# Placing the two column halves of a down-projection step around the up projection in an expert layer

**Profiler page.** One profiled execution on the slowest core, in us unless ns is written; L12 is line 12 of the kernel. 1 busy time (PEld: TensorE's weight loads), 2 busy tenths in 40 slices (PEclk: granted clock), 3 DMA queues, 4 the chain that ended last, 5 costly groups with the idle time before them and its releaser, 6 DMA issues.

```text
span 3014.8 us, 50621 instructions
## 1 busy us (share of the span) xinstructions
PE 2956.1 (98%) x19610; PEld 2730.2 (91%) x19610; DVE 2307.9 (77%) x3555; ACT 1913.4 (63%) x3129; POOL 199.2 (7%) x191
## 2 busy tenths in 40 slices
PE   6999999997999999999999999999999999999998
PEld 5888876787999999999999999999999999999997
DVE  5789938558787778787878787787778787878776
ACT  6154568544666666667676667666666666676664
POOL 0000000001010101010101010110101010101000
PEclk9999999998999999999999999999999999999999
DMA  9421267336676757585857676766767575858573
GB/s 344 152 81 60 63 226 258 134 119 252 259 257 238 272 215 296 210 310 200 302 222 286 241 280 228 274 253 254 271 225 287 213 288 205 314 211 300 220 271 102
DMA packets 140946, 692.87 MB, mean 230 GB/s; under 512 B 11040, under 2 KB 48432, under 8 KB 116912
## 3 DMA queue, kind: packets, MB, share of 16 engines
q1 hardware_dynamic: 131680, 663.55, 58.4%
q0 software_dynamic: 8128, 25.17, 3.8%
q10 hardware_dynamic: 912, 1.00, 0.2%
HBM read 650.35 MB, written 39.34 MB: 229 GB/s over the span
## 4 chain that ended last, share of the span: by engine, by line
PE 76%; DVE 1%; DMA 0%; ACT 0%; issue 0%; POOL 0%; POOLq 0%; ACTq 0%; DVEq 0%
PE psG L1919 35%; PE psG L1921 15%; PE psY L1956 5%; PE psY L1958 5%; PE psY L1959 5%; PE psY L1957 5%; PE psY L1939 4%; PE psY L1932 1%; PE psY L1856 0%; DMA xg<-xhat_d,iall 0%; DVE vals L1369 0%; DVE idxu L1372 0%; DVE affT L1375 0%; ACT xst L2136 0%; POOL out L2009 0%
## 5 line engine op out<-in xcount | busy, mean ns | idle before, releaser
L1919 PE MATMUL psG<-xe,w_gu_hi_part 128*128 128x384 f32 x5632 | 1610.8, 349 | 0.2 <-DVE xe L2275 0.2
L1921 PE MATMUL psG<-xe,w_gu_lo_part 128*128 128x192 f32 x5632 | 1385.5, 246 | 0.0
L1921 PEld LDWEIGHTS psG<-xe,w_gu_lo_part 128*128 128x128 f32 x5632 | 1080.4, 192 | 8.5
L1919 PEld LDWEIGHTS psG<-xe,w_gu_hi_part 128*128 128x128 f32 x5632 | 1064.4, 189 | 11.6 <-DVE xe L2275 0.6
L2190 DVE TENSOR_TENSOR w_gu_lo_part<-raw_gu,w_gu_hi_part 128x1024 fp32r<-128x1024 f32 x704 | 858.4, 1221 | 114.1 <-ACT w_gu_hi_part L2068 112.0
L2068 ACT ACTIVATE w_gu_hi_part<-raw_gu 128x1024 fp32r<-128x1024 f32 x704 | 734.5, 1046 | 10.3 <-DMA raw_gu<-in_w_gu 10.3
L2096 ACT ACTIVATE low<-psG 128x384 f32<-128x384 f32 x352 | 172.6, 490 | 549.7 <-PE psG L1921 549.7
L2225 DVE TENSOR_TENSOR gu<-psG,low 128x384 f32<-128x384 f32 x352 | 195.7, 556 | 349.2 <-ACT low L2096 349.2
L2195 DVE TENSOR_TENSOR w_dn_lo_part<-raw_dn,w_dn_hi_part 128x1024 fp32r<-128x1024 f32 x352 | 430.9, 1224 | 1.6 <-ACT w_dn_hi_part L2079 1.3
L2079 ACT ACTIVATE w_dn_hi_part<-raw_dn 128x1024 fp32r<-128x1024 f32 x352 | 367.2, 1043 | 0.4 <-PE psY L1959 0.4
L1939 PE MATMUL psY<-w_dn_lo_part,hs 128*64 128x256 f32 x1216 | 331.5, 273 | 0.0
(11 more groups left out here) (232 smaller groups left out, 3222.9 us busy)
## 6 DMA issues: line engine op xcount, KB each, us to landing
raw_gu<-in_w_gu SPq DMA_DIRECT2D x176, 2048.0 KB, 8.0
raw_dn<-in_w_down SPq DMA_DIRECT2D x176, 1024.0 KB, 9.3
shared<-in_ada_w SPq DMA_DIRECT2D x8, 2048.0 KB, 9.1
w_raw<-in_w_in SPq DMA_DIRECT2D x20, 512.0 KB, 5.4
bias<-in_bias SPq DMA_DIRECT2D x6, 1536.0 KB, 14.3
shared<-in_ada_pairs SPq DMA_DIRECT2D x4, 2048.0 KB, 16.6
qk_d<-shared SPq DMA_DIRECT2D x8, 768.0 KB, 4.0
qk<-qk_d SPq DMA_DIRECT2D x8, 768.0 KB, 6.7
```

Source lines behind the costliest of these rows:

```text
L1919: pe.matmul(bank[:, 0:2 * CAP], wh, xe[:, :, k, :, :].rearrange("p b s a -> p s a b"), start=(k == 0), stop=False, skip_group_check=True)
L1921: mm = pe.matmul(bank[:, 0:CAP], wl, xe[:, :, k, 0, :].rearrange("p b a -> p a b"), start=False, stop=(k == KD - 1), skip_group_check=True)
```

**Starting point.**

| | before |
|---|---|
| median of the runs | 3015.37 us |
| the profiled execution's own time | 3016.57 us |
| its span | 3014.8 us |
| granted TensorE clock, mean | 0.994 |
| TensorE matmuls busy | 2956.1 us (98%) |
| VectorE busy | 2307.9 us (77%) |
| ScalarE busy | 1913.4 us (63%) |
| TensorE idle before L1919, all experts | 0.2 us |
| TensorE idle before L1956 | 0.0 us |

**Reference program.**

```python
g, idx = lax.top_k(aff.T, cap)            # cap = 64 (prompt) or 128 (sample)
xe = hf[idx]                              # 16 experts, D_MODEL = 1024
hid = jax.nn.silu(jnp.einsum('ecd,edf->ecf', xe, w_gate)) * jnp.einsum('ecd,edf->ecf', xe, w_up)
ye = jnp.einsum('ecf,efd->ecd', hid, w_down) * g[..., None].astype(h.dtype)   # D_EXPERT = 2816
y = jnp.zeros((n, D), h.dtype).at[idx.reshape(-1)].add(ye.reshape(-1, D))
```

**Modification.** The down step of two steps ago is cut at its two column halves. From step 2 to step 19 of each expert the first half (four matmuls, banks 0 and 2) now stands between the gate and the up matmuls, and the second half (banks 1 and 3) stands where the whole step stood. The waits for the low weights, for the hidden values and, at down step 0, for `y_scaled` go with the first half. The number and shapes of the matmuls stay.

```diff
--- before.py
+++ after.py
@@ -1900,7 +1900,7 @@
                 pe.wait_ge(merged, 10)
                 fill(3)
 
-                def gate_up(e, i, first, last, ahead=None):
+                def gate_up(e, i, first, last, ahead=None, between=None):
 
                     a = i % 2
                     n = e * FT + i
@@ -1910,6 +1910,8 @@
                         pe.wait_ge(gu_sum, n - 1)
                     parts = PARTS if first and i == 0 else 1
                     for part, m in itertools.product(range(parts), range(2)):
+                        if between is not None and m == 1:
+                            down(e, between, first, ahead is not None, (0,))
                         if parts == PARTS and m == 0:
                             pe.wait_ge(x_lo, part + 1)
                         pe.wait_ge(gu_lo, 2 * n + m + 1)
@@ -1939,19 +1941,19 @@
                     return pe.matmul(psY[0:CAP_P, 2 + h, half * 256:(half + 1) * 256], hs[:, i % HS, P:CAP], cols,
                                      start=False, stop=False, skip_group_check=True)
 
-                def down(e, i, first, ahead):
+                def down(e, i, first, ahead, halves=(0, 1)):
                     n = e * FT + i
-                    if not ahead:
+                    if halves[0] == 0:
                         pe.wait_ge(dn_lo, n + 1)
                         pe.wait_ge(hid_lo, n + 1)
-                    if i == 0:
+                    if i == 0 and halves[0] == 0:
                         if first:
                             pe.wait_ge(merged, 7)
                         else:
                             pe.wait_ge(y_scaled, 4 * e)
                     st, en = i == 0, i == FT - 1
                     s_hi, pp, s_lo = (hs[:, i % HS, at * P:(at + 1) * P] for at in range(3))
-                    for h in range(2):
+                    for h in halves:
                         wh, wl = (paired(w[:, i % DS, h * 512:(h + 1) * 512]) for w in (d_hi, d_lo))
                         pe.matmul(psY[:, h, :], s_hi, wh, start=st, stop=False)
                         pe.matmul(psY[:, h, :], s_hi, wl, start=False, stop=False)
@@ -1959,17 +1961,18 @@
                         mm = pe.matmul(psY[:, 2 + h, :], pp, wh, start=st, stop=en, skip_group_check=True)
                         if not ahead:
                             mm = small_down(i, h, en)
-                    mm.then_inc(dn_done, 1)
+                    if halves[-1] == 1:
+                        mm.then_inc(dn_done, 1)
 
                 def expert(e, first, last):
                     for i in range(FT - 2):
 
                         ahead = i - BEHIND if i > BEHIND else None
-                        gate_up(e, i, first, last, ahead)
+                        gate_up(e, i, first, last, ahead, i - BEHIND if i >= BEHIND else None)
                         if i == 0 and not first:
                             down(e - 1, FT - 1, e == 1, False)
                         if i >= BEHIND:
-                            down(e, i - BEHIND, first, ahead is not None)
+                            down(e, i - BEHIND, first, ahead is not None, (1,))
 
                     gate_up(e, FT - 2, first, last, FT - 2 - BEHIND)
                     gate_up(e, FT - 1, first, last, FT - 1 - BEHIND)
```

**Effect.** Change in run time: +0.58%.

The changed kernel takes 3032.93 us (median of four runs, 3032.37 to 3033.69) against 3015.11 us before (four runs, 3014.23 to 3015.53): a ratio of 1.0058, 95% interval 1.0046 to 1.0070, or 17.8 us more.

The account below looks back on a forecast made before the run. TensorE, never idle at the projections, was taken to bound the expert stage. Matmul distances summed to zero; fifteen experts at 1.1 us (0.97 wait, about 0.1 restart) gave 16 us. The forecast was 3032 us, range 3025 to 3037.

Parts of the forecast that it names:

- Nothing but a wait or a distance between matmuls can move the time: Expert stage: TensorE is never idle at the projections and every matmul stays, so only new waits or changed distances count.
- The distances between matmuls cancel: Each of 288 steps: 0.03 us saved at up's first pair, 0.03 lost at first down matmul; zero within some 3 us.
- The length of the wait: Down step 0, fifteen experts: TensorE stands still 0.97 us for `y_out`, plus about 0.1 us for restarting with unhidden weight load.
- The other waits keep their room: Down step 0's other waits, such as low down weights ready at 1447.95, were claimed to cost nothing after the move.
- The way to the other side: No restarts or 0.03 us losses, 9 us saved at up's first pair, half the wait gone: about 3014 us.

**Why the prediction was right.**

The forecast was 3032 us, from a sum of 16 us on top of 3015.4; that makes 3031.4, so the forecast stands 0.6 above its own sum. Measured were 3032.9 us, 17.8 us above the 3015.1 of before. The main cause of the loss is that down step 0 of each expert after the first, once its first half stands between gate and up, reaches its wait for `y_scaled` before VectorE has ended the last operation of `y_out` (VectorE's reading out of `psY`) for the previous expert: fifteen waits, each costing 1.16 us, 17.4 us in all. By then VectorE has already read `psY`, which the down step overwrites: its last read ended at 1453.19 + 1.21 = 1454.40 us and TensorE was ready at 1454.74. What TensorE waits for is only the scaling of `yp` behind that read. With down step 0 alone put back whole behind up the kernel took 3015.3 us; with down step 0 alone dealt (its first half between gate and up) and the other seventeen put back, 3032.6; with the whole change and a wait for the last reader of `psY` only, 3016.0. The same looser wait in the kernel before left its time unchanged (3014.8 us beside 3015.1).

**Nothing but a wait or a distance between matmuls can move the time.** Right. TensorE runs without idle time through the experts and has none later in which to recover, so each stall went into the time in full: from the first `y_out` to the last, with fifteen stalls between them, the traces show 2140.3 us instead of 2123.0.

**The distances between matmuls cancel.** Right. The prediction set 0.03 us saved at up's first pair against 0.03 us lost at the first down matmul. After the change these took 0.16 instead of 0.19 us and 0.24 instead of 0.22, a step stayed at 6.44 us, and with 17 of the 18 dealt steps of each expert kept the kernel took 3015.3 us, the time of before within 0.1%. Why the distances are what they are was not tested. In the Trainium skill, "TensorE: Matmul & The Clock Gate", section "LDWEIGHTS (loading the stationary operand)", a load takes its columns divided by 1.2, in ns, which makes 107 ns for 128 columns. The durations that the profile before lists for loads are longer, and come near the rule only in what a column adds: the mean is 192 ns for 128 columns and 136 for 64, so 56 ns for 64 columns, where the rule gives 53.

```profile
L1921 PEld LDWEIGHTS psG<-xe,w_gu_lo_part 128*128 128x128 f32 x5632 | 1080.4, 192 | 8.5
L1939 PEld LDWEIGHTS psY<-w_dn_lo_part,hs 128*64 128x64 f32 x1216 | 165.4, 136 | 0.0
```

The distances would fit a load of 107 ns: a 192-column matmul gives the next one its start after 0.08 us, about 0.03 short of that, and about 0.03 shows up in the start after next, as 0.19 instead of 0.16 and as 0.24 instead of 0.22. That the load is the reason stays an inference.

**The length of the wait.** Right in its first term, low in its second. The prediction took 0.97 us from the time at which TensorE would be ready to the end of `y_out`'s last operation. After the change TensorE was ready at 1454.66 + 0.08 = 1454.74 us and that operation ended at 1454.43 + 1.28 = 1455.71: 0.97 us. For the restart the prediction estimated 0.1 us; it was 0.19: 0.15 from the operation's end to the first down matmul at 1455.86, and 0.04 because the matmul behind it came 0.29 instead of 0.25 us later. Fifteen times 0.09 is 1.35 us, most of the 1.8 us by which the sum of 16 fell short.

**The other waits keep their room.** Missed, though small. It was argued from the low down weights of step 0 in a middle expert, which were ready at 1447.95 us for a down step that started at 1453.05: 5.1 us of room. Expert 0 had less. The two engines there before the change:

```profile
739.76 1.22 DVE L2195 TENSOR_TENSOR w_dn_lo_part<-raw_dn,w_dn_hi_part 128x1024 fp32r<-128x1024 f32 x1
```

```profile
742.76 0.41 PE L1956 MATMUL psY<-w_dn_hi_part,hs 128*128 128x512 f32 x1
```

That is 742.76 - 740.98 = 1.78 us of room for a step that moved 2.2 us forward. After the change TensorE had to wait there:

```profile
736.11 0.36 DVE L2235 TENSOR_TENSOR hid<-sl,gu 128x192 f32<-128x192 f32 x1 [0.52 <-ACT sl L2105]
736.99 1.23 DVE L2193 TENSOR_TENSOR w_gu_lo_part<-raw_gu,w_gu_hi_part 128x1024 fp32r<-128x1024 f32 x1 [0.52 <-ACT w_gu_hi_part L2071]
...
738.47 1.22 DVE L2198 TENSOR_TENSOR w_dn_lo_part<-raw_dn,w_dn_hi_part 128x1024 fp32r<-128x1024 f32 x1
```

```profile
739.19 0.25 PE L1923 MATMUL psG<-xe,w_gu_lo_part 128*128 128x192 f32 x1
739.75 0.48 PE L1958 MATMUL psY<-w_dn_hi_part,hs 128*128 128x512 f32 x1 [0.31 <-DVE w_dn_lo_part L2198]
740.07 0.38 PE L1959 MATMUL psY<-w_dn_lo_part,hs 128*128 128x512 f32 x1
```

Two things set expert 0 apart, and no run takes them singly. In a middle expert the last down step of the previous one, about 2.2 us of TensorE's time, stands between steps 0 and 1, and expert 0 has none; and in expert 0 VectorE waits twice for 0.52 us on ScalarE ahead of these weights, which it doesn't in the middle expert read here. The wait costs 0.56 - 0.08 = 0.48 us and 0.07 in the next distance, 0.55 us once, and the 0.6 us by which the trace grew ahead of the first `y_out` bears it out. With it the sum is 17.4 + 0.6 = 18.0 us beside the measured 17.8.

**The way to the other side**, a time of about 3014 us, needed the savings at up's first pair without the restarts and the losses at the down matmuls, and VectorE at `y_out` sooner. That mix did not come: the savings brought the losses with them, the restarts cost 0.19 us each, the step stayed at 6.44 us, and VectorE ran straight from the low down weights into `y_out` as before, whose end stood 0.97 us behind the point at which TensorE was ready, in the rows of before and of after alike.

**A trap in the page.** The busy time of the first gate and up matmul rose from 1610.8 to 1625.7 us, nearly the size of the loss, yet it stood at 1624.9 us in a kernel of 3015.3 us and at 1611.6 in one of 3032.6. The listed durations overlap (about 0.35 us each, one start every 0.27 us), and a group's busy time counts an overlap within the group once; other matmuls set between its own part the records and the busy time grows, while the mean duration didn't (349 ns before, 347 after). The Trainium skill, "Trainium Kernel Development and Optimization", section "Performance Expectations", says that matmul busy time is a poor measure of distance from the limit because matmuls are pipelined; the trace agrees, as TensorE's busy share is 98% in the kernels of 3015 and of 3033 us alike.

**What to carry to other kernels.**

Before work is moved forward in the program of an engine that never idles, look up every wait that moves with it and its room at the new place. Here the room was 1.2 us and the step moved by 2.2 us, and only at one step in eighteen. Look then at what the wait really protects: waiting for the mark of the last reader of the buffer, instead of the one set an operation later, was worth 16.9 of the 17.8 us in the new order and nothing in the old one. Price the first iteration by its own rows, since its neighbours and its engines' leads differ: here its room was 1.78 us where a middle one had 5.1.

**What the runs showed of the hardware.**

A stall of TensorE behind VectorE costs more than the time to the end of the operation waited for. In all fifteen stalls behind the last operation of `y_out`, 0.14 to 0.15 us pass from that end, as the profile lists it, to the first matmul's start, and the next matmul comes 0.04 us later than without a stall. This was the same, within 0.01 us, in the kernel with all steps dealt and in the one with only down step 0 dealt. It isn't one figure for every stall: in expert 0, behind the split of the low down weights, the first matmul started 0.06 us after the listed end (738.47 + 1.22 = 739.69, then 739.75) and the next came 0.07 us late. What makes the difference is open.

The clock was not lowered by a stall of this length. These windows of the changed kernel are the 145 us before such a stall, 1 us inside it and the 10 us behind it (busy us and instructions by engine, then granted clock, DMA share, GB/s). All three show a granted clock of 1.00, the 2.4 GHz level:

```profile
1300.00:1445.00 145.00, 144.05 (x977) 138.68 (x976) 113.36 (x169) 96.45 (x151) 12.18 (x11) 1.00 0.68 253
1454.80:1455.80 1.00, 0.11 (x2) 0.00 (x0) 1.00 (x2) 0.00 (x0) 0.95 (x1) 1.00 0.64 254
1456.00:1466.00 10.00, 10.00 (x67) 9.52 (x68) 8.88 (x14) 6.67 (x11) 4.31 (x5) 1.00 1.01 288
```
